# Input gates copied out of PSUM by ScalarE, and four changes of order, in a hybrid RG-LRU and mLSTM block

## The edit

1. The bank of the input gates is read by ScalarE alone: beside the exponential of the forget part it now copies the input part with its bias into g_A, and VectorE subtracts in SBUF later. The bank's release is then ScalarE's, not the third VectorE step's.
2. The step RA (four exponentials of the recurrence on ScalarE, two products on VectorE) moves behind the second half of the values.
3. In the merge GM stands before GR and BM before BR; the two swap their buffers with it. The end of the kernel has the same order, with ET earlier.
4. The constants are loaded ahead of the rows of x, and the square of the next rows is taken ahead of the scaling of the present ones.
5. The first tile's input gates stand in its first period rather than ahead of it.
6. The small product rhsd is made in step GC instead of GD.

```diff
-        merge = [(k, t - 1, d, 0) for d in range(KC) for k in ("GR", "GM", "BR", "BM")]
+        merge = [(k, t - 1, d, 0) for d in range(KC) for k in ("GM", "GR", "BM", "BR")]
...
+    if not prev:
+        yield ("GA", t, 0, 0)
     yield ("MX", t, h, 0)
...
+    if not prev:
+        yield ("GB", t, 0, 0)
     yield ("RX", t, h, 0)
+    if not prev:
+        yield ("GB", t, 1, 0)
     yield ("RX", t, h, 1)
+    if not prev:
+        yield ("GB", t, 2, 0)
...
+    if not prev:
+        yield ("GC", t, 0, 0)
     yield ("MZ", t, h, 0)
...
     yield from gaps[0]
+    if not prev:
+        yield ("GD", t, 0, 0)
+        yield ("GE", t, 0, 0)
     yield ("QK", t, h, 0)
...
     yield ("DR", t, h, 0)
-    yield ("RA", t, h, 0)
     yield ("KB", t, h, 0)
     yield ("VV", t, h, 0)
     yield from gaps[3]
     yield ("MO", t, h, 0)
     yield ("KB", t, h, 1)
     yield ("VV", t, h, 1)
+    yield ("RA", t, h, 0)
...
+    yield ("DM", -1, 3, 0)
+    yield ("DR", -1, 3, 0)
+    yield ("X1", 0, 0, 0)
     for s in range(NSUB):
-        yield ("X1", 0, 0, s)
+        if s < NSUB - 1:
+            yield ("X1", 0, 0, s + 1)
         yield ("X2", 0, 0, s)
         yield ("X3", 0, 0, s)
-    yield ("DM", -1, 3, 0)
-    yield ("DR", -1, 3, 0)
-    yield ("GA", 0, 0, 0)
-    for i in range(3):
-        yield ("GB", 0, i, 0)
-    yield ("GC", 0, 0, 0)
-    yield ("GD", 0, 0, 0)
-    yield ("GE", 0, 0, 0)
...
         elif st == "GA":
-            groups.append((("gi", t), [(v_g, 8 * t + 3), (a_lf, 2 * t + 1)]))
+            groups.append((("gi", t), [(a_lf, 3 * t + 2)]))
...
                 q.act(g_lf, bank(BANK["gi", t])[32:36, :], AF.Exp, bias=nbf[:, 0:1], scale=-1.0).then_inc(a_lf, 1)
-                q.wait_ge(a_lf, 2 * t + 1)
+                q.act(g_A, bank(BANK["gi", t])[0:4, :], AF.Identity, bias=bif[:, 0:1]).then_inc(a_lf, 1)
+                q.wait_ge(a_lf, 3 * t + 1)
                 q.act(g_lf, g_lf, AF.Ln, bias=1.0).then_inc(a_lf, 1)
...
-                q.wait_ge(pe_if, t + 1)
-                q.stt(g_A, bank(BANK["gi", t])[0:4, :], bif[:, 0:1], g_B, ALU.add, ALU.subtract).then_inc(v_g, 1)
+                q.tt(g_A, g_A, g_B, ALU.subtract).then_inc(v_g, 1)
...
-            elif st == "GD":
+            elif st == "GC":
                 q.wait_ge(a_ex, 3 * t + 1)
                 q.wait_ge(v_set, 2)
                 q.wait_ge(pe_gt, 2 * t)
                 q.tt(rhsd[:], dl[:].unsqueeze(2).to_broadcast([4, 4, 4]), eye4bc[:], ALU.mult).then_inc(v_rh, 1)
...
-        input_rows(0)
-        input_rows(1)
         for dst, src in ((ident32[:], cid_d), (pv[:], pvec_d), (bif[:], bif_d), (maskT[:], cmask_d)):
             q.dma(dst, src).then_inc(ld_const, 16)
-        input_rows(2)
-        input_rows(3)
+        for k in range(4):
+            input_rows(k)
```

More of the change, by code:

```diff
@@ L222, in steps @@
     yield ("E0", *prev, 0)
-    yield ("GR", p, 0, 0)
+    yield ("GM", p, 0, 0)
     yield ("E1", *prev, 0)
@@ L229, in steps @@
     yield ("RY", *prev, 0)
+    yield ("ET", *prev, 0)
     yield ("RZ", *prev, 1)
     yield ("RY", *prev, 1)
-    yield ("ET", *prev, 0)
-    yield ("GM", p, 0, 0)
+    yield ("GR", p, 0, 0)
+    yield ("BM", p, 0, 0)
     yield ("BR", p, 0, 0)
-    yield ("BM", p, 0, 0)
     for d in range(1, KC):
-        for k in ("GR", "GM", "BR", "BM"):
+        for k in ("GM", "GR", "BM", "BR"):
             yield (k, p, d, 0)
@@ L448, in build @@
         elif st == "GR":
-            groups.append((("gr", t, i), [(a_tf, 16 * t + 2 * i + 1)]))
+            groups.append((("gr", t, i), [(a_tf, 16 * t + 2 * i + 2)]))
         elif st == "GM":
-            groups.append((("gm", t, i), [(a_tf, 16 * t + 2 * i + 2)]))
+            groups.append((("gm", t, i), [(a_tf, 16 * t + 2 * i + 1)]))
         elif st == "BR":
-            groups.append((("br", t, i), [(v_y1, 8 * t + i + 1)]))
+            groups.append((("br", t, i), [(v_y2, 8 * t + i + 1)]))
         elif st == "BM":
-            groups.append((("bm", t, i), [(v_y2, 8 * t + i + 1)]))
+            groups.append((("bm", t, i), [(v_y1, 8 * t + i + 1)]))
         elif st == "WO":
@@ L752, in scalar_program @@
                 q.wait_ge(a_ss, k)
-                q.wait_ge(pe_xT, k)
-                q.act(xs[:], xin, AF.Square, accum_out=ss[:, s:s + 1]).then_inc(a_ss, 1)
+                if t == 0:
+                    squares = hn[:].rearrange("p a b -> p (a b)")
+                else:
+                    q.wait_ge(pe_xT, k)
+                    squares = xs[:]
+                q.act(squares, xin, AF.Square, accum_out=ss[:, s:s + 1]).then_inc(a_ss, 1)
             elif st == "X2":
@@ L845, in scalar_program @@
                 q.act(tz[:, s, :], bank(BANK["rz", n]), AF.Tanh, scale=0.5).then_inc(a_tz, 1)
+            elif st == "GM":
+                q.wait_ge(pe_gm, 8 * t + i + 1)
+                q.wait_ge(pe_gt, 2 * (t + 1) + 2 if t + 1 < NT else 0)
+                q.wait_ge(v_y1, 8 * t + i)
+                q.act(trm[:, 0, :], bank(BANK["gm", t, i]), AF.Tanh, scale=0.5).then_inc(a_tf, 1)
             elif st == "GR":
                 q.wait_ge(pe_gr, 8 * t + i + 1)
[L848 to L852, removed]
                 q.wait_ge(v_yT, 8 * t + i)
-                q.act(trm[:, 1, :], bank(BANK["gm", t, i]), AF.Tanh, scale=0.5).then_inc(a_tf, 1)
+                q.act(trm[:, 1, :], bank(BANK["gr", t, i]), AF.Tanh, scale=0.5).then_inc(a_tf, 1)
             elif st == "WO":
@@ L888, in vector_program @@
                 q.wait_ge(pe_xT, 4 * t + s + 1)
-                q.wait_ge(pe_gm, 8 * (t - 2))
+                q.wait_ge(pe_gr, 8 * (t - 2))
                 q.tt(xnT[:, t % 3, :, s * 128:(s + 1) * 128], bank_bf(BANK["xT", t, s]).rearrange("p (k t) -> p k t", k=KC),
@@ L900, in vector_program @@
                     q.cp(Gext[:, 0:1], Gext[:, 4:5]).then_inc(v_gx, 1)
-                q.wait_ge(a_lf, 2 * t + 2)
+                q.wait_ge(a_lf, 3 * t + 3)
                 q.wait_ge(p_set, 2)
@@ L1040, in vector_program @@
                 q.stt(yrT[:, yr_slot(t, c), :], tz[:, s, :], 1.0, hh[:, s, :], ALU.add, ALU.mult).then_inc(v_yr, 1)
+            elif st == "BM":
+                m = 8 * t + i
+                q.wait_ge(pe_bm, m + 1)
+                q.wait_ge(a_tf, 16 * t + 2 * i + 1)
+                q.wait_ge(v_yT, m)
+                q.stt(y1[:], trm[:, 0, :], 1.0, bank(BANK["bm", t, i]), ALU.add, ALU.mult).then_inc(v_y1, 1)
             elif st == "BR":
@@ L1043, in vector_program @@
                 q.wait_ge(pe_br, m + 1)
[L1044 to L1049, removed]
                 q.wait_ge(a_tf, 16 * t + 2 * i + 2)
-                q.stt(trm[:, 1, :], trm[:, 1, :], 1.0, bank(BANK["bm", t, i]), ALU.add, ALU.mult).then_inc(v_y2, 1)
+                q.stt(trm[:, 1, :], trm[:, 1, :], 1.0, bank(BANK["br", t, i]), ALU.add, ALU.mult).then_inc(v_y2, 1)
                 q.wait_ge(v_y1, m + 1)
```

## What the kernel has to compute

```python
xn = rms_norm(x, g_pre)
proj = jnp.einsum("bsd,de->bse", xn, w_in)
...
r_x, r_z, m_x, m_z, m_o, m_i, m_f, gate_r, gate_m = ...
u = causal_dwconv(r_x, rg_conv_w, rg_conv_b)
h_r = rg_lru(u, headwise(u, rg_w_a) + rg_b_a, headwise(u, rg_w_x) + rg_b_x, rg_lambda)
y_r = h_r * silu(r_z)
c = silu(causal_dwconv(m_x, ml_conv_w, ml_conv_b))
q, k, v = headwise(c, ml_w_q), headwise(c, ml_w_k) / 16, headwise(m_x, ml_w_v)
i_pre, logf = m_i + ml_b_i, log_sigmoid(m_f + ml_b_f)
h_m = mlstm_chunkwise(q, k, v, i_pre, logf)          # chunks of 128, 4 heads of 256
...                                                  # sigmoid(m_o) gate, group norm, skip
y_m = h_m * silu(m_z)
y = sigmoid(gate_r) * (y_r @ w_branch_r) + sigmoid(gate_m) * (y_m @ w_branch_m)
out = x + rms_norm(y @ w_out, g_post)
```

## The kernel as it stood

| | |
|---|---|
| median of 3 runs | 1822.35 us |
| profiled execution: its time, its span | 1822.02 us, 1820.2 us |
| TensorE busy | 1565.1 us, 86% |
| VectorE busy | 1059.0 us, 58% |
| ScalarE busy | 1033.7 us, 57% |
| GpSimd busy | 484.6 us, 27% |
| TensorE busy in the stretch from 682 to 910 us | 203.48 us of 228 |
| first projection of the first period begins | 51.93 us |
| gate weights wx issued, and first matmul of the recurrence's gates | 16.43 us, 69.90 us |
| key transposes begin, fourth period of the seventh tile | 1483.25 us |
| granted TensorE clock over the span, this core | 0.947 |

### One profiled run, no edit

The page is one execution under the profiler, slowest core; times in us unless marked ns, Lnnn a source line. Parts: engine busy times, 40 slices in busy tenths (PEclk is TensorE's granted clock), DMA queues, the critical chain, the costliest instruction groups (busy, mean ns, idle before and its releaser), DMA issues.

```text
span 1820.2 us, 27777 instructions; the slowest of 8 cores (1802.9 to 1820.2 us)
## 1 busy us (share of the span) xinstructions
PE 1565.1 (86%) x8800; PEld 816.1 (45%) x8800; DVE 1059.0 (58%) x2356; ACT 1033.7 (57%) x1715; POOL 484.6 (27%) x1066
## 2 busy tenths in 40 slices
PE   1878789988899889998899978998899979999795
PEld 0444444444454444544454444544445544454442
DVE  2366546665556666666566565566656665566633
ACT  2566556654666645666566645765456664556511
POOL 5343323332122130222322222221312223211202
PEclk9788799998999999998999989998999998999898
DMA  9765467756443273433644255442644337332654
GB/s 179 172 138 134 100 125 177 187 148 200 154 139 122 82 240 102 145 93 116 220 134 133 96 164 164 122 125 73 232 133 133 102 97 225 104 118 75 213 169 139
DMA packets 130632, 260.52 MB, mean 143 GB/s; under 512 B 16312, under 2 KB 16696, under 8 KB 130488
## 3 DMA queue, kind: packets, MB, share of 16 engines
q1 hardware_dynamic: 115784, 235.65, 40.8%
q0 software_dynamic: 14704, 23.09, 8.7%
HBM read 244.02 MB, written 37.75 MB: 155 GB/s over the span
## 4 chain that ended last, share of the span: by engine, by line
PE 50%; DVE 22%; ACT 12%; issue 8%; DMA 4%; POOL 2%; SPq 1%; DVEq 0%; POOLq 0%; ACTq 0%
PE ps L551 49%; DVE s_hh L77 4%; ACT L63 3%; DVE s_a2s L66 2%; ACT s_a2s L63 2%; DVE s_scm L74 2%; DVE s_Cst L74 2%; DMA s_ring<-wbf 2%; DMA wbf<-s_ring 2%; DVE s_ymT L66 1%; DVE s_trm L74 1%; DVE s_to_ L74 1%; ACT s_wva L63 1%; DVE s_hh L74 1%; ACT s_ti L63 1%
## 5 line engine op out<-in xcount | busy, mean ns | idle before, releaser
L551 PE MATMUL ps<-s_xnT,s_ring 128*128 128x512 bf16 x3072 | 708.8, 382 | 17.1 <-ACT s_wva L63 9.7
L551 PEld LDWEIGHTS ps<-s_xnT,s_ring 128*128 128x128 bf16 x3072 | 299.8, 98 | 366.2 <-issue 36.2
L63 ACT ACTIVATE s_trm<-ps 128x512 f32<-128x512 f32 x128 | 76.6, 598 | 180.5 <-PE ps L551 180.4
L63 ACT ACT_TABLE_LOAD x105 | 134.7, 1283 | 63.0 <-PE ps L551 60.5
L551 PE MATMUL ps<-s_ring,s_yT 128*128 128x512 bf16 x512 | 135.7, 424 | 23.1 <-DMA s_ring<-wbf 21.4
L66 POOL TENSOR_TENSOR s_rs<-s_epsv,s_neghalf 128x4 f32<-128x4 f32 x32 | 32.6, 1019 | 458.4 <-DVE s_epsv L74 450.6
L551 PE MATMUL ps<-s_yrT,s_ring 128*128 128x512 bf16 x512 | 123.6, 385 | 21.6 <-DVE s_yrT L74 17.1
L551 PE MATMUL ps<-s_ring,s_xnT 128*128 128x256 bf16 x1024 | 130.6, 284 | 0.8 <-ACT s_wva L63 0.7
L74 DVE SCALAR_TENSOR_TENSOR s_hh<-ps,s_hh 128x512 f32<-128x512 f32 x64 | 44.1, 689 | 144.6 <-ACT s_tz L63 144.5
L63 ACT ACTIVATE s_hn<-s_to_,s_nmr,s_rs 128x256 bf16<-128x256 f32 x128 | 66.2, 588 | 105.3 <-DVE s_nmr L74 105.3
L551 PE MATMUL ps<-s_ymT,s_ring 128*128 128x512 bf16 x512 | 120.9, 379 | 3.8 <-DVE s_scm L74 2.1
(11 more groups left out here) (138 smaller groups left out, 2661.7 us busy)
## 6 DMA issues: line engine op xcount, KB each, us to landing
s_ring<-wbf SPq DMA_DIRECT2D x624, 256.0 KB, 3.1
s_xt<-x SPq DMA_DIRECT2D x63, 512.0 KB, 4.5
s_ring<-wbig POOLq DMA_DIRECT2D x80, 256.0 KB, 6.4
wbf<-s_ring SPq DMA_DIRECT2D x80, 256.0 KB, 6.3
out<-s_xt SPq DMA_DIRECT2D x32, 512.0 KB, 5.6
s_yT<-wqkv POOLq DMA_DIRECT2D x2, 512.0 KB, 27.5
s_obuf<-x SPq DMA_DIRECT2D x1, 512.0 KB, 20.4
s_wv<-wqkv POOLq DMA_DIRECT2D x1, 512.0 KB, 39.9
```

What stands on the lines that cost most here:

```text
L63: return self.on(self.eng.activation(out, in_, func, **kw))
L551: return q.on(eng.matmul(out, lhsT, rhs, start=start, stop=stop))
```

## Expected

The prediction took TensorE, busy for 86% of the span, to bound the kernel, its idle time being what can be won. 28 + 15 + 10 + 7 = 60 us, less 12 us, gave 1822 - 48 = 1774 us, range 1748 to 1800 us.

## Timing with the edit

Run time went down by 4.4%.

The changed kernel takes 1742.8 us (median), against 1822.35 us before. The ratio of the two is 0.9559 with a 95% interval of [0.9532, 0.9587], which is 80 us of 1822.35 with an interval of 75 to 85 us. Every ratio leaves out the executions in which one die or both ran slower at a lower granted clock.

A forecast was written before the change was run, and what follows sets the result against it.

The forecast's parts named there:

- the four terms of the sum: Gains forecast: 28 us input gates' bank, 15 us exponentials behind values, 10 us mLSTM side first, 7 us start; 60 us together.
- The gates' bank: Fourth periods: ScalarE's copy removes the 7.06 us gate wait, but the next bank limits the gain to some 4 us a tile, 28 us.
- The exponentials behind the values: TensorE's 36.1 us wait for scaled values on ScalarE: about half comes back, 15 us, as state copies still stand behind the exponentials.
- The mLSTM side first: In the merge, this order hides most of TensorE's 17.1 us wait for the recurrent outputs, 10 us.
- The start: First projection, at 51.93 us, could begin near 30 us; gate weights landing at 62.8 us take back all but about 7 us.
- The 12 us taken off for a denser TensorE that meets late ring weights and VectorE's backlog: Deduction of 12 us from the 60 us sum, for late ring weights and VectorE's backlog in the fourth head.
- The time of a tile: Steady tile taken as about 227.5 us, TensorE busy for 203.5 us, leaving about 24 us idle a tile to win.
- The rival of 1797 us: VectorE and ring loads pace the fourth head, gate wait reappears whole; only some 25 us won; within 2% had chance 0.26.

## Looking back

### Why the prediction was right in direction and too small in size

The prediction was 1774 us, in a range of 1748 to 1800 us. The measured 1742.8 us lies 5 us below the range. It was right that the kernel would be faster by over 2%. It forecast 48 us of gain, and 80 us came. The main cause of the gain is that four waits of TensorE went, 50.1 us for the bank of the input gates, 36.1 us for the scaled values, 17.1 us for the recurrent output and 11.6 us for the 4x16 product rhsd, and that only part of them came back as other waits: TensorE stood idle 68 us less and was busy 12 us less. The largest share came from the fourth periods: the gates' bank read by ScalarE, together with rhsd moved forward, won 32.8 us by themselves (1787.52 us, ratio 0.982 [0.9802, 0.9839]).

The way from 48 to 80.4 us: 12 us were taken off that were not lost, rhsd had no term and was worth 13.9 us, the four terms of the sum made 61.8 us one by one against the forecast 60, and the four together made 4.7 us more than that (66.5 us), which no run explains: 12 + 13.9 + 1.8 + 4.7 = 32.4 us. The four terms come near their sum by luck: two were too small, one too large and one right for another reason.

- **The gates' bank, forecast 28 us: right in kind, too high alone.** The step was that a wait of 7.06 us would be won only as far as the next bank allows, some 4 us in each of seven periods. The trace shows just that: waits of 2.25 and 0.94 us for the recurrent product in place of it. With this part alone the kernel won 20.8 us. In its trace the waits for the ring, for the last output rows and for the scaled values were longer by 3.5, 3.4 and 2.0 us. The wait for rhsd was not (11.4 us, 11.6 before).
- **rhsd, not in the sum: the step that failed most.** The change moves this small product forward on VectorE, and the forecast gave the move no term, though TensorE waited 11.6 us for it in six pieces before. Taking it out of the full change costs 13.9 us by the ratios (1758.9 us in place of 1742.8). It won 4.2 us alone, 12.0 us on top of the gates and 8.4 us on top of the exponentials. In the full change without it TensorE waited 6.6 us for it and was busy 6.4 us longer for the same matmuls, so about half of its worth is matmuls that took less time. A likely reason, which no run isolates, is that rhsd stands just behind the wait for the ring's weights. In the seventh tile the granted clock behind its wait was 0.70 to 0.80, and without it 1.00. Why it is worth so little alone is settled only in part: in that trace the ring wait was 4.1 us longer and TensorE busy 3.2 us longer, with ring waits of up to 5.1 us and granted clocks of 0.82 to 0.89 in the fourth periods of tiles 2 to 7.
- **The exponentials behind the values, forecast 15 us, half of the 36.1 us wait: mis-sized.** The whole wait went, and a wait for the state update grew from 9.1 to 27.9 us. Alone the move won 19.7 us net, 1.55 and 1.6 us in a steady first and second period. That is after a loss of about 7 us in the first tile, where VectorE stood 5.03 us for a square that now comes behind the exponentials, and held up a state update that didn't need it.
- **The mLSTM side first, forecast 10 us: mis-sized.** Alone it won 14.9 us. The recurrent output's wait of 17.1 us left only a wait of 2.2 us at the end, so nearly all of it was won and not a part.
- **The start, forecast 7 us: right number, wrong reason.** The forecast had the first projection beginning near 30 us and the gate weights, landing at 62.8 us, as what takes back all but 7 us of it. With the start alone 6.4 us were won. But the projection began at 45.53 us (51.93 before), and in the full change those weights were issued at 21.99 us and landed 28.4 us later, at 50.4 us, and TensorE first used them at 64.42 us, 14 us later. The first scaling waited for GpSimd instead, until 31.39 us, where it had begun at 19.83 us: its reciprocal root stood behind the issue of the weights, which now begins at 14.06 us (8.50 before), and behind the building of the diagonals, which had been moved ahead of it. That made the gates' product begin 5.6 us later (42.00 us, 36.38 before). What won was to take the rest of the gates' work out of the way of the first projection, 12.0 us. In the full change the lead is gone by the end of the first tile. The loss of 6.9 us by the exponentials there would account for it, but the gates' bank alone was 6.1 us ahead at that point, so the first tile stays open by some 6 us.
- **The 12 us taken off for a denser TensorE that meets late ring weights and VectorE's backlog: wrong in sign.** The wait for ring weights stayed at 20.8 us (21.4 before), and the mean granted clock of the eight cores rose from 0.953 to 0.961. TensorE's busy time fell by 12.2 us at the same 8800 matmuls. The Trainium skill, in "TensorE: Matmul & The Clock Gate", section "Wait — 56ns, not 53.3ns?", gives a start-to-start of 426.7 ns for 512 columns at the lower level and 215.7 ns at the upper. By that page the two levels differ by nearly a factor of two, and this trace agrees: eight such matmuls took 3.60 us at the one and 1.90 us at the other, and a single one 0.63 and 0.38 us, which makes (3.60 - 0.63) / 7 = 0.424 us and (1.90 - 0.38) / 7 = 0.217 us each (the single one of 0.63 us is from the run of the full change with rhsd put back).
- **The time of a tile, given as 227.5 us with TensorE busy for 203.5: misread, without effect on the sum.** The 203.5 us belong to a stretch of 228 us, which is longer than a tile. By the starts of the s_hn transposes (722.53 to 934.32 us) a steady tile took 211.8 us with TensorE busy for 190.7, so 21 us of it were idle and not 24. The same stretch of the changed kernel took 202.1 us, with TensorE busy for 190.7.
- **The rival of 1797 us, in which VectorE and the ring loads set the pace of the fourth period and the gate wait comes back whole: did not come.** Of 7.06 us in the seventh tile, 3.2 came back.

The measured parts make 32.8 (gates with rhsd) + 19.7 + 14.9 + 6.4 = 73.8 us of 80.4. The 6.6 us left are of the size of the summed uncertainty, with about 3 us for each run. Part of them may be what rhsd adds beside the exponentials: the two together won 28.1 us, 4.2 us more than the 19.7 and 4.2 us of each alone.

### What to carry to other kernels

Where results pass through a fixed round of buffers, a wait is won only up to the next buffer of the round: look who empties the next two, and take the difference. Give every moved instruction its own term, however small: a 4x16 product late in VectorE's order held TensorE for 11.6 us in sum. The same holds for small steps behind new loads: a reciprocal root of 0.55 us on GpSimd, behind the issue of weights and the building of diagonals, set the start of the first scaling. And when a step is moved behind another on one engine, look what else stands behind it there, for another engine may wait in its own order for that and hold up work that needs none of it.

### What the runs showed of the hardware

The price of a wait on TensorE depends on what stands near it. In the seventh tile, around and behind a wait of 2.2 to 2.4 us for weights, the granted clock was 0.66 of full speed (2.4 GHz), as a mean over 5 us, in both kernels. Without a further wait the next 5 us had 1.00. With a further wait of only 0.91 us the next 6 us had 0.70, and the 8 us after them 0.80. It is not the same each time: in the fifth tile of the full change, with no second wait, the two stretches of 5 us behind the ring wait still had 0.66 and 0.75, hardly more than the 0.66 and 0.70 of the same tile with rhsd put back. So a single stretch proves little. Over the fourth periods of tiles 2 to 7 the mean granted clock, counted from the end of the ring wait, was with rhsd in its old place and with it moved (one trace each, six periods in each mean):

| beside rhsd | 0 to 6 us, old, moved | 6 to 12 us, old, moved |
|---|---|---|
| nothing | 0.88, 0.68 | 0.60, 0.76 |
| gates' bank | 0.85, 0.89 | 0.54, 0.85 |
| exponentials | 0.75, 0.80 | 0.60, 0.78 |
| all other parts | 0.80, 0.77 | 0.66, 0.78 |

From 6 to 12 us none of the 24 periods with rhsd in its old place had more than 0.72, and 14 of the 24 with it moved had. With rhsd moved alone the first 6 us lost what the next 6 won, and that kernel was hardly faster (4.2 us). The wait is not the only thing that keeps the clock low there: in the second tile with the gates' bank alone TensorE did not wait for rhsd, and the stretch still had 0.50.

Less idle time did not by itself make the matmuls faster. The gates' bank alone and the exponentials alone each took about 20 us off the span, and TensorE's busy time stayed at 1565.2 and 1565.7 us (1565.1 before). With rhsd moved as well it was 1556.3 and 1559.2 us, and 1552.9 us in the full change.
